# Attention whose values are TensorE's weights, with probabilities divided ahead of their transposition, in a hybrid attention and expert block

## The chip, the cores and the metric

The kernel runs on one core of a Trainium2 chip. Its time is that of one execution on the device, in microseconds (us), the median of several runs. One more execution is profiled, and all rows below come from it.

## The reference

One encoder block over 256 tokens of width 1024. Cut to what matters here:

```python
mod = silu(c) @ w_ada + b_ada                  # six vectors of 1024: shift, scale, gate, twice
h = rms_norm(x, g_attn_pre) * (1 + scale_a) + shift_a
proj = h @ w_in                                # q, k, v | q latent, kv latent, rope key | two gates of 1024
p = softmax(q @ k.T / 8 + bias, masked)        # 8 heads of 64: neighbourhood attention
o_na = p @ v
p = softmax((q_nope @ k_nope.T + q_rope @ k_rope.T) / sqrt(96))   # 8 heads: latent attention
o_mla = p @ v
merged = sigmoid(gate_na) * (o_na @ w_na_up) + sigmoid(gate_mla) * (o_mla @ w_mla_up)
x = x + gate_a * rms_norm(merged @ w_out, g_attn_post)
h = rms_norm(x, g_ffn_pre) * (1 + scale_f) + shift_f
y = experts(h)                                 # the best 4 of 32 for each token, weighted and summed
x = x + gate_f * rms_norm(y, g_ffn_post)
```

## The kernel before

The kernel is written out engine by engine: each engine has a queue of its own, in the order of its block of code, and waits on semaphores. Nothing plans the order but the code. Lists made ahead of the build (`front_jobs`, `front_units`) say in which order the banks of PSUM are filled and drained, by which engine, and in which order weights are loaded.

*Weights.* SyncE (SP) loads units of up to 1 MB into a ring. In the front part six slots go round, and a unit is loaded when the one six before it has been used; the queue is in order, so a load that waits holds back those behind it. A product with a weight unit is done in two parts (`split_product`, L1482): ScalarE copies the unit's high part (`make_hi`, L437, its instruction at L442), another engine subtracts that from the unit to make the low part (`make_lo`, L447, at L451), and PE multiplies both parts with the activations. For the gates POOL makes the low parts, for all others VectorE (DVE).

*Ahead of the attention.* Modulations 0 and 1, the norm and its transposition, the latent products, q, k and v, the normed latents, their products and the rotation of the decoupled part (`rope`, on POOL).

*Attention.* There are 16 turns, n = 0 to 15: two branches, two tiles of 128 tokens, four pairs of heads. In a turn PE transposes the probabilities of pair n (L1608), makes the scores of pair n+2 (`scores`, L1594), and multiplies the transposed probabilities of pair n with the values (L1618), the probabilities being its weights and 64 columns of values what moves. VectorE drains the scores (L1181, L1184), takes their maximum (L1187) and its negative (L1188). ScalarE takes the exponentials (`softmax`, L921) and copies the transposed probabilities (L931). In turns 2, 6, 10 and 14 PE also does the 48 products of one gate block (`two_tiles`), and in every turn VectorE adds a unit of a late modulation into `acc` (`ada_unit`, L1079), four units to each of modulations 2, 4, 3 and 5, whose rows PE then sums (`mod`, L1451) in turns 4, 8, 12 and 15. `start_acc` on POOL clears such an `acc` and starts the load of its bias row. Every fourth turn VectorE inverts the sums of eight heads and multiplies the attention's output with that (L1199, L1201). Behind the loop PE transposes the four outputs (L1628), and ScalarE and VectorE split them in two parts (`turned`) for the up products.

*Experts.* 32 steps, in pairs; weights come in units of 1 MB, and one PE product covers half of the array's columns, so that two run side by side. Each pair's outputs go back to the tokens by products of both tiles (`combine`, L1797, closed by a product with zeros, L1807), which VectorE adds to `out_acc` (`add_pair`, L1387).

*The end.* The last pair's sum, squares by ScalarE (`squares`, L852), the inverse root by POOL (`inverse_root`, L735 and L737), and VectorE's two output steps for each tile (L1438, L1439).

Of the kernel before, what the change touches and what calls it, by code (L numbers as in the profile page):

```python
# [27 lines left out]
P = 128  # L28
# [37 lines left out]
def front_jobs():  # L66
# [37 lines left out]
    for tt in range(TT):  # L104
        for g in range(2):
            job("act", "mqT", tt, g)
    job("dve", "s", 0)
    job("dve", "s", 1)
    for n in range(16):
        job("act", "pT", n)  # L110
        if n + 2 < 16:
            job("dve", "s", n + 2)
        if n % 4 == 3:
            job("dve", "o", n // 4)
        if n % 4 == 2:
            for tt in range(TT):
                job("dve", "gate", n // 4, tt)
        if n in MOD_AFTER:
            mod(MOD_AFTER[n])
    for a in range(4):  # L120
        job("dve", "oT", a)
# [24 lines left out]
MOD_AFTER = {4: 2, 8: 4, 12: 3, 15: 5}  # L146


def front_units():
# [5 lines left out]
    units += [("v", u, ("pe", ("v", 1))[u]) for u in range(2)]  # L155
    units += [("uq", u, ("pe", ("uq", 1, 1))[u]) for u in range(2)] + [("ukv", 0, ("ukv", 1, 1))]
    for n in range(16):
        units.append(("ada", ADA_LATE[n // 4], n % 4, "dve"))
        if n % 4 == 2:
            units += [("gate", n // 4, u, ("pe", ("gate", n // 4, 1))[u]) for u in range(2)]  # L160
# [36 lines left out]
def build(nc, x, c, w_ada, b_ada, g_attn_pre, g_attn_post, w_in, b_gate, na_rpb, q_norm_g, kv_norm_g,  # L197
# [9 lines left out]
    bank_last = {}  # L207
    for key, eng in jobs:
        seen[eng] += 1
        if key[0] == "o":  # L210
            bank = 6 + key[1] % 2
        else:
            bank, turn = turn % 6, turn + 1
        fills += key[0] != "o"
        table[key] = (fills, bank, bank_last.get(bank), eng, seen[eng])
        bank_last[bank] = key
    front_drains = dict(seen)

    with ExitStack() as ctx:
# [19 lines left out]
        mx = tile("mx", [P, 2, 2])  # L239
        nmx = tile("nmx", [P, 2, 2])  # L240
# [34 lines left out]
        o_sb = at("o_sb", A_G3, [P, 4, NA_W])  # L275
# [3 lines left out]
        oT = at("oT", A_MQK, [P, 8, TT * P], F32R)  # L279
        oT_lo = at("oT_lo", A_MQK + 8 * K, [P, 8, TT * P], F32R)  # L280
# [68 lines left out]
        front_hi, front_lo, front_lo_pool = sem("front_hi"), sem("front_lo"), sem("front_lo_pool")  # L349
# [15 lines left out]
        share_made = sem("share_made")  # L365
        places_turned, places_out, order_made, in_order, placed = (
# [80 lines left out]
        def make_lo(eng, *name):  # L447
# [4 lines left out]
                              ALU.subtract).then_inc(front_lo_pool if name[0] == "gate" else front_lo, 1)  # L452

        def made_lo(eng, *name):
            before = split_names[:split_names.index(name) + 1]
            gates_before = sum(u[0] == "gate" for u in before)
            if name[0] == "gate":
                eng.wait_ge(front_lo_pool, gates_before)
            else:
                eng.wait_ge(front_lo, len(before) - gates_before)  # L460
# [168 lines left out]
        def _(pool):  # L629
# [46 lines left out]

            for tt in range(TT):
# [12 lines left out]
            for i in range(2, 6):  # L690
                start_acc(i)
                if i == 2:

                    filled(pool, "hT", 0, 0)
                    pool.dma_start(gbc[:, 0, :], g_ffn_pre.to_broadcast([P, D])).then_inc(gain_pre_in, 16)
# [3 lines left out]
                if i == 4:  # L699
                    drained(pool, "mod", 2, 1)  # L700
                    pool.dma_start(gbc[:, 1, :], g_ffn_post.to_broadcast([P, D])).then_inc(gain_post_in, 16)
            for u in range(2):
                make_lo(pool, "gate", 3, u)
# [136 lines left out]
            pool.wait_ge(ms, 5)  # L840
            inverse_root(4, st[:, 48:50])
# [3 lines left out]
        def _(act):  # L845
# [69 lines left out]
            def softmax(n):  # L915
# [4 lines left out]
                for hh in range(2):  # L920
                    ins = act.activation(p_sb[:, n % 2, hh], s_sb[:, n % 2, hh], ACT.Exp,  # L921
                                         bias=nmx[:, n % 2, hh:hh + 1], accum_out=lsum[:, 2 * n + hh:2 * n + hh + 1])
                ins.then_inc(exps, 1)

            softmax(0)
            softmax(1)
            for n in range(16):
# [111 lines left out]
            act.wait_ge(comb_used, PAIRS)  # L1039
            act.wait_ge(u_made, NE)  # L1040
            squares([(out_acc[:, tt], (glu, lin)[tt][:].rearrange("p g n -> p (g n)"), D) for tt in range(TT)], 4)
# [3 lines left out]
        def _(dve):  # L1045
# [106 lines left out]
            for name in "kv":  # L1152
                for u in range(2):
                    make_lo(dve, name, u)
            for tt in range(TT):
                b = take(dve, "dve", "v", tt)
                dve.tensor_copy(v_na[:, tt], b[:]).then_inc(out_dve, 1)
            for tt in range(TT):
                b = take(dve, "dve", "cqT", tt)
                dve.tensor_copy(cT[:, 0:3, tt * P:(tt + 1) * P], b[:, 0:3 * P].rearrange("p (c t) -> p c t", c=3)).then_inc(out_dve, 1)  # L1160
            for tt in range(TT):
                for half in range(2):
                    b = take(dve, "dve", "uq", tt, half)
                    dve.tensor_copy(qm[:, tt, half * 384:(half + 1) * 384], b[:, 0:384]).then_inc(out_dve, 1)
            for tt in range(TT):
# [4 lines left out]
            def scores(n):  # L1170

# [766 lines left out]
```

## Time and profile before

| | |
|---|---|
| median of 3 runs | 1370.33 us (1370.33 to 1371.19) |
| the profiled execution | 1371.1 us |
| its span, first to last instruction | 1369.3 us |
| PE busy | 1239.2 us, 91% |
| VectorE, ScalarE, POOL busy | 39%, 24%, 16% |
| the chain that ended last | PE 82%, DVE 6%, DMA 5%, ACT 3% |

The profile page gives sums over the span, in which the expert stage has by far the largest part. For the front part one reads views of a stretch: busy time in a window, the instructions in order of time, and the chain of waits, which follows the last instruction back to what released it. Engines are PE, its weight loads PEld, DVE, ACT, POOL and the queue of SP. A busy PE is not a PE at its peak, as ends of products are modelled.

### The profile page before, as it was taken

To read this page: it belongs to the slowest core of one execution; us is meant where nothing else is said; L and a number is where in the kernel's file an instruction comes from. 1 tells how busy PE (TensorE), PEld (TensorE's weight loads), DVE (VectorE), ACT (ScalarE), POOL (GpSimd) and SP (SyncE) were. 2 spreads that over 40 slices of the span, in tenths; PEclk is the share of its full clock that TensorE was granted. 3 is DMA by queue.
4 is the path that set the end of the run, shared out by engine and by line. 5 is a ranking of instruction groups with operands and counts; after the bars stand their busy time and mean duration, and the time that the engine had idled before them with its cause. 6 is when DMAs were issued, how large, how long until landed. Compare 5 with 4: busy or idle time off the path is not lost.

```text
span 1369.3 us, 17487 instructions
## 1 busy us (share of the span) xinstructions
PE 1239.2 (91%) x5900; PEld 602.2 (44%) x5901; DVE 529.4 (39%) x625; ACT 335.4 (24%) x478; POOL 213.9 (16%) x371
## 2 busy tenths in 40 slices
PE   4899977686789999999999999999999999999993
PEld 1685655565623433333433434343433434343331
DVE  3453777664522332402223433222332404243333
ACT  1242233343212222211212222111222212121212
POOL 1322232311211112100102111010112101011000
PEclk9899788898589999999999999999999999999996
DMA  9854565645389999999799999988999999999993
GB/s 363 248 189 169 169 207 189 215 150 209 155 325 410 424 424 425 425 426 425 268 413 372 426 426 426 425 328 347 390 405 425 425 426 426 425 425 425 424 424 138
DMA packets 76262, 470.15 MB, mean 343 GB/s; under 512 B 7968, under 2 KB 8112, under 8 KB 25536
## 3 DMA queue, kind: packets, MB, share of 16 engines
q1 hardware_dynamic: 73408, 460.10, 83.6%
q0 software_dynamic: 2816, 9.55, 2.1%
q8 instruction: 24, 0.39, 0.1%
q14 instruction: 14, 0.11, 0.0%
HBM read 466.99 MB, written 2.62 MB: 343 GB/s over the span
## 4 chain that ended last, share of the span: by engine, by line
PE 82%; DVE 6%; DMA 5%; ACT 3%; issue 2%; SPq 1%; POOL 0%; DVEq 0%; ACTq 0%; POOLq 0%
PE bank L1738 35%; PE bank L1752 18%; PE bank L1498 10%; PE bank L1712 5%; DMA t_ring<-in_w 3%; PE bank L1797 3%; DMA t_ring<-in_w_ada 2%; PE bank L1767 1%; PE bank L1725 1%; PE bank L1618 1%; DVE t_nmx L1188 1%; SPq L569 1%; DVE a_acc L1079 1%; PE bank L1780 1%; PE bank L1594 1%
## 5 line engine op out<-in xcount | busy, mean ns | idle before, releaser
L1738 PE MATMUL bank<-t_ring,a_tok 128*64 128x512 f32 x1216 | 272.9, 597 | 2.5 <-DMA t_ring<-in_w 2.4
L1752 PE MATMUL bank<-t_ring,a_uT 128*64 128x512 f32 x1152 | 256.1, 597 | 14.2 <-issue 11.1
L1738 PE MATMUL bank<-a_more_ring,a_tok 128*64 128x512 f32 x1152 | 259.7, 600 | 0.0
L1369 DVE SCALAR_TENSOR_TENSOR a_ys_lo<-bank,a_share,a_ys_hi 64x512 fp32r<-64x512 f32 x128 | 90.5, 747 | 213.5 <-ACT a_ys_hi L1000 212.5
L1016 ACT ACTIVATE a_lin<-bank 128x512 f32<-128x512 f32 x64 | 38.3, 598 | 520.3 <-PE bank L1738 514.9
L1738 PEld LDWEIGHTS bank<-t_ring,a_tok 128*64 128x64 f32 x1216 | 85.3, 137 | 171.4 <-issue 171.3
L1752 PEld LDWEIGHTS bank<-t_ring,a_uT 128*64 128x64 f32 x1152 | 82.0, 137 | 174.6 <-issue 174.6
L1399 DVE TENSOR_SCALAR a_glu<-bank 128x512 f32<-128x512 f32 x64 | 41.8, 689 | 284.2 <-PE bank L1738 284.2
L1738 PEld LDWEIGHTS bank<-a_more_ring,a_tok 128*64 128x64 f32 x1152 | 78.9, 137 | 152.2 <-issue 152.0
L1000 ACT ACTIVATE a_ys_hi<-bank,a_share 64x512 fp32r<-64x512 f32 x128 | 80.5, 677 | 224.1 <-PE bank L1752 223.3
L804 POOL COPY a_pick<-a_which_e 128x1 f32 (+1 forms) x32 | 8.2, 256 | 622.9 <-PE bank L1738 605.6
L1498 PE MATMUL bank<-t_ring_lo,a_hT 128*128 128x512 f32 (+1 forms) x288 | 92.5, 401 | 3.6 <-DVE a_mT_lo L1126 1.9
L1387 DVE TENSOR_TENSOR a_out_acc<-bank,a_out_acc 128x1024 f32<-128x1024 f32 x32 | 37.7, 1220 | 76.0 <-PE bank L1807 76.0
L1712 PE MATMUL bank<-a_sel,a_xs_hi 128*128 128x128 f32 x304 | 61.7, 286 | 3.3 <-issue 3.3
L1498 PEld LDWEIGHTS bank<-t_ring_lo,a_hT 128*128 128x128 f32 x288 | 56.7, 201 | 16.3 <-DVE a_hT_lo L1126 2.1
L1712 PE MATMUL bank<-a_sel,a_xs_lo 128*128 128x128 f32 x304 | 60.6, 282 | 0.0
L442 ACT ACTIVATE t_ring_lo<-t_ring 128x2048 fp32r<-128x2048 f32 (+2 forms) x25 | 46.7, 1880 | 38.5 <-PE bank L1498 38.5
L1712 PEld LDWEIGHTS bank<-a_sel,a_xs_hi 128*128 128x128 f32 x304 | 48.0, 199 | 16.0 <-issue 16.0
L790 POOL TENSOR_SCALAR a_wsel<-t_con,a_scW 128x128 f32<-128x128 f32 x64 | 50.1, 794 | 2.9 <-POOL a_scW L765 2.9
L1377 DVE TENSOR_REDUCE a_share<-bank 128x4 f32<-128x1024 f32 x16 | 19.6, 1225 | 78.6 <-PE bank L1780 78.6
L451 DVE TENSOR_TENSOR t_ring_lo<-t_ring,t_ring_lo 128x2048 fp32r<-128x2048 f32 (+2 forms) x17 | 38.0, 2252 | 28.7 <-ACT t_ring_lo L442 28.7
L1712 PEld LDWEIGHTS bank<-a_sel,a_xs_lo 128*128 128x128 f32 x304 | 48.1, 199 | 0.0
(265 smaller groups left out, 1306.6 us busy)
## 6 DMA issues: line engine op xcount, KB each, us to landing
t_ring<-in_w SPq DMA_DIRECT2D x256, 1024.0 KB, 15.2
a_more_ring<-in_w SPq DMA_DIRECT2D x128, 1024.0 KB, 16.2
t_ring<-in_w_ada SPq DMA_DIRECT2D x24, 1024.0 KB, 5.2
t_ring<-in_w_in SPq DMA_DIRECT2D x14, 1024.0 KB, 5.4
t_ring<-in_w_out SPq DMA_DIRECT2D x4, 1024.0 KB, 4.9
a_gates<-in_b_gate POOLq DMA_DIRECT2D x2, 1024.0 KB, 6.5
t_ring<-in_w_na_up SPq DMA_DIRECT2D x2, 1024.0 KB, 4.9
t_ring<-in_w_mla_up SPq DMA_DIRECT2D x2, 1024.0 KB, 4.9
```

The source lines that it names most:

```text
L442: act.activation(hi_of(*name)[:, 0:n], unit_at(*name)[:, 0:n], ACT.Copy).then_inc(front_hi, 1)
L451: eng.tensor_tensor(lo_of(*name)[:, 0:n], unit_at(*name)[:, 0:n], hi_of(*name)[:, 0:n].bitcast(F32), ALU.subtract).then_inc(front_lo_pool ...
L790: ins = pool.tensor_scalar(wsel[:, tt, :, x], slots, scW[:, x, tt:tt + 1], scW[:, x, TT + tt:TT + tt + 1], ALU.is_equal, ALU.mult)
L1000: act.activation(ys_hi[rows, g, part], ps[4 + g][rows, :], ACT.Copy, scale=share[rows, g, part:part + 1]).then_inc(ys_act, 1)
L1016: act.activation(lin[:, g].rearrange("p (j k q) -> p j k q", j=2, k=2), pairs[:, 1, g], ACT.Copy).then_inc(lin_raw, 1)
L1369: dve.scalar_tensor_tensor(ys_lo[rows, g, part], ps[4 + g][rows, :], share[rows, g, part:part + 1], ys_hi[rows, g, part].bitcast(F32), ALU ...
L1399: dve.tensor_scalar(glu[:, g].rearrange("p (j k q) -> p j k q", j=2, k=2), pairs[:, 0, g], LIMIT, None, ALU.min).then_inc(glu_made, 1)
L1498: last_product = pe.matmul(b, lhs, rhs, start=(whole[0] and which == 0 and i == 0 and part == 0), stop=(whole[1] and which == 1 and i == c ...
L1712: ins = pe.matmul(target[:, cc * P:(cc + 1) * P], src[:, tt, k], sel[:, tt, g].rearrange("p x s -> p (x s)"), start=(i == 0 and tt == 0), ...
L1738: ins = pe.matmul(ps[2 * g + c // 2][h * HALF:(h + 1) * HALF], tok[:, g, k, x], w[:, c * BANK:(c + 1) * BANK], start=False, stop=(k == KD ...
L1752: ins = pe.matmul(ps[4 + g][rows * HALF:(rows + 1) * HALF], uT[:, g, 2 * (blk // 2) + k, blk % 2], w[:, k, part * BANK:(part + 1) * BANK], ...
L1797: pe.matmul(ps[4 + 2 * tt + part][:], wT[:, g, part, tt], rows[:, g, part], start=(g == 0 and i == 0 and not with_b2), stop=(i == 1), skip ...
```

## The change

In the attention, the division by the softmax sums moves ahead of the transposition: VectorE inverts the two sums of a pair, and ScalarE multiplies its probabilities with that. Scores are drained with the opposite sign, and their minimum takes the place of the negated maximum. The product with the values has the values as weights, on one half of the array's columns for each head of the pair, and the 128 transposed probabilities move; its output is already transposed, and is split in two parts straight from its bank in turns 7, 8, 12 and behind the loop. Each turn takes a quarter of a gate's products, ahead of the product with the values. VectorE makes the low parts for the gates, and ScalarE their high parts in other turns. Modulation 2 goes ahead of the attention; the other late ones are summed in turns 4, 9 and 14. At the end, the last pair is combined tile by tile, and each tile has its own square, root and output.

```diff
-MOD_AFTER = {4: 2, 8: 4, 12: 3, 15: 5}
+MOD_AFTER = {4: 4, 9: 3, 14: 5}
+OUT_AFTER = {7: 0, 8: 1, 12: 2}
+ADA_AT = [n for n in range(14) if n not in MOD_AFTER]
...
+    units += [("ada", 2, u, "dve") for u in range(4)]
     units += [("uq", u, ("pe", ("uq", 1, 1))[u]) for u in range(2)] + [("ukv", 0, ("ukv", 1, 1))]
+    units += [("gate", 0, 0, "pe"), ("gate", 0, 1, ("gate", 0, 1))]
...
@@ POOL
+            start_acc(2)
...
-                if i >= 3:
-                    for u in range(2):
-                        make_lo(pool, "gate", i - 3, u)
...
@@ ScalarE
+            make_hi(act, "gate", 0, 0)
...
-                                         bias=nmx[:, n % 2, hh:hh + 1], accum_out=lsum[:, 2 * n + hh:2 * n + hh + 1])
+                    ins = act.activation(p_sb[:, n % 2, hh], s_sb[:, n % 2, hh], ACT.Exp, scale=-1.0,
+                                         bias=least[:, n % 2, hh:hh + 1], accum_out=lsum[:, 2 * n + hh:2 * n + hh + 1])
...
+            def divide(n):
+                act.wait_ge(inv_made, n + 1)
+                for hh in range(2):
+                    ins = act.activation(p_sb[:, n % 2, hh], p_sb[:, n % 2, hh], ACT.Copy, scale=linv[:, 2 * n + hh:2 * n + hh + 1])
+                ins.then_inc(divided, 1)
...
                 if n + 2 < 16:
                     softmax(n + 2)
-                if n % 4 < 2:
-                    make_hi(act, "gate", n // 4, n % 4)
+                if n % 4 == 0:
+                    make_hi(act, "gate", n // 4, 1)
+                if n % 4 == 2 and n < 12:
+                    make_hi(act, "gate", n // 4 + 1, 0)
+                if n + 2 < 16:
+                    divide(n + 2)
+                if n in OUT_AFTER:
+                    a = OUT_AFTER[n]
+                    turned(oT, 4 * (a // 2), a % 2, "o", a)
...
+            turned(oT, 4, 1, "o", 3)
             make_hi(act, "up", 0, 0)
             make_hi(act, "up", 0, 1)
-            for a in range(4):
-                turned(oT, 4 * (a // 2), a % 2, "oT", a)
...
@@ VectorE
+            for u in range(2):
+                ada_unit(2, u)
...
+            for u in range(2, 4):
+                ada_unit(2, u)
...
+            make_lo(dve, "gate", 0, 0)
...
-                link(dve.tensor_reduce(mx[:, n % 2], s_sb[:, n % 2], AX, ALU.max))
-                dve.tensor_scalar(nmx[:, n % 2], mx[:, n % 2], -1.0, None, ALU.mult).then_inc(negmax, 1)
+                dve.tensor_reduce(least[:, n % 2], s_sb[:, n % 2], AX, ALU.min).then_inc(negmax, 1)
+
+            dve.wait_ge(gain_post_in, 16)
+            mod_drain(2)
+            def invert(n):
+                dve.wait_ge(exps, n + 1)
+                dve.reciprocal(linv[:, 2 * n:2 * n + 2], lsum[:, 2 * n:2 * n + 2]).then_inc(inv_made, 1)
...
             for n in range(16):
                 if n + 2 < 16:
                     scores(n + 2)
-                ada_unit(2 + n // 4, n % 4)
...
+                if n % 4 == 0:
+                    make_lo(dve, "gate", n // 4, 1)
+                if n % 4 == 2 and n < 12:
+                    make_lo(dve, "gate", n // 4 + 1, 0)
+                if ada_at(n):
+                    ada_unit(*ada_at(n))
+                if n + 2 < 16:
+                    invert(n + 2)
+                if n % 4 >= 2:
+                    tt = n % 4 - 2
+                    b = take(dve, "dve", "gate", n // 4, tt)
...
+                if n in OUT_AFTER:
+                    a = OUT_AFTER[n]
+                    turned(oT, oT_lo, 4 * (a // 2), a % 2, "o", a)
...
@@ PE
+            def gate_part(n):
+                g, u, tt = n // 4, n % 4 // 2, n % 2
+                b = bank("gate", g, tt) if u else open_bank(pe, "gate", g, tt)
+                split_product(("gate", g, u), [b[:]], lambda nb, i, part, w: (h_parts[part][:, 4 * u + i, tt * P:(tt + 1) * P], w[:, i]),
+                              (u == 0, u == 1), tt == 1)
+
+            mod(2)
             scores(0)
             scores(1)
             for n in range(16):
-                pe.wait_ge(exps, n + 1)
+                pe.wait_ge(divided, n + 1)
...
                     scores(n + 2)
+                gate_part(n)
                 drained(pe, "pT", n)
...
-                        ins = pe.matmul(o[:, hd * 64:(hd + 1) * 64], pT[:, n % 2, 2 * hh + kc], vv[:, kc, hd * 64:(hd + 1) * 64], start=(kc == 0), stop=(kc == 1))
+                        ins = pe.matmul(o[hh * 64:(hh + 1) * 64, hp * P:(hp + 1) * P], vv[:, kc, hd * 64:(hd + 1) * 64], pT[:, n % 2, 2 * hh + kc],
+                                        start=(kc == 0), stop=(kc == 1), skip_group_check=True)
...
-            for a in range(4):
-                drained(pe, "o", a)
-                b = open_bank(pe, "oT", a)
-                for cc in range(4):
-                    ins = pe.transpose(b[:, cc * P:(cc + 1) * P], o_sb[:, a, cc * P:(cc + 1) * P], ident)
-                ins.then_inc(full_f, 1)
...
+                    for tt in range(TT):
+                        products(0, tt)
+                        many(count, lambda: products(1, tt))
+                        pe.matmul(ps[5 + 2 * tt][:, 0:2], zero[:], zero[:, 0:2], start=False, stop=True, skip_group_check=True).then_inc(last_rows, 1)
```

## Rows read from the trace of the kernel before

**Rows 1.** Busy time by stretch: start:end, length, PE, PEld, DVE, ACT, POOL, clock, DMA, GB/s.
```profile
172.00:184.00 12.00, 5.37 (x25) 4.47 (x25) 11.76 (x11) 6.00 (x10) 6.75 (x3) 0.66 0.44 133
...
1000.00:1280.00 280.00, 276.24 (x1374) 114.08 (x1372) 93.52 (x106) 64.21 (x85) 38.02 (x72) 1.00 1.01 425
```
**Rows 2.** Chain of waits through the attention: start, length, what.
```profile
127.71 0.64 PE bank L1594 x2
...
175.81 2.96 DVE t_nmx L1188
...
184.19 12.08 PE bank L1498 x48
...
267.06 2.99 PE bank L1451 x4
...
273.39 5.85 PE bank L1498 x24
```
**Rows 3.** Timeline of the attention: start, length, instructions [idle before <-releaser].
```profile
162.00 0.60 PE L1608 MATMUL bank<-t_con,a_p_sb 128*128 128x128 f32 x4
...
164.02 0.69 DVE L1181 SCALAR_TENSOR_TENSOR a_s_sb<-bank,a_tab 128x512 f32<-128x512 f32 x1 [1.12 <-PE bank L1594]
...
165.54 2.60 DVE L1079 SCALAR_TENSOR_TENSOR a_acc<-t_ring,t_st,a_acc 128x1024 f32<-128x1024 f32 x2
165.67 0.51 ACT L921 ACTIVATE a_p_sb<-a_s_sb,t_nmx 128x256 f32<-128x256 f32 x1 [2.37 <-DVE t_nmx L1188]
...
166.66 0.57 ACT L931 ACTIVATE a_pT<-bank 128x512 f32<-128x512 f32 x1
...
168.17 0.20 DVE L1199 RECIPROCAL t_linv<-t_lsum 128x8 f32<-128x8 f32 x1
...
172.25 1.89 ACT L442 ACTIVATE t_ring_lo<-t_ring 128x2048 fp32r<-128x2048 f32 x1
...
174.23 4.51 POOL L451 TENSOR_TENSOR t_ring_lo<-t_ring,t_ring_lo 128x2048 fp32r<-128x2048 f32 x1 [2.22 <-ACT t_ring_lo L442]
...
264.95 1.10 PE L1618 MATMUL bank<-a_v_m,a_pT 128*128 128x64 f32 x8 [0.75 <-ACT a_pT L931]
...
274.14 4.48 DVE L451 TENSOR_TENSOR t_ring_lo<-t_ring,t_ring_lo 128x2048 fp32r<-128x2048 f32 x2
```
**Rows 4.** Timelines of VectorE and POOL ahead of the attention.
```profile
106.50 0.69 DVE L1157 COPY a_v_na<-bank 128x512 f32<-128x512 f32 x1 [5.75 <-PE bank L1498]
...
115.35 2.49 DVE L1164 COPY a_qm<-bank 128x384 f32<-128x384 f32 x4 [6.29 <-PE bank L1553]
...
124.59 2.48 DVE L1168 COPY a_mkT<-bank 96x512 f32<-96x512 f32 x4 [6.75 <-PE bank L1577]
...
67.72 0.22 POOL L670 TENSOR_TENSOR a_rope_s<-a_lat,t_con 128x16 f32<-128x16 f32 x1 [23.94 <-ACT a_lat L879]
...
121.53 0.45 POOL L675 TENSOR_TENSOR a_qm<-a_rope_s 128x128 f32<-128x128 f32 x1
```
**Rows 5.** DMA issues on the page: count, KB each, median us to landing.
```profile
t_ring<-in_w_in SPq DMA_DIRECT2D x14, 1024.0 KB, 5.4
```
**Rows 6.** Chain of waits at the end.
```profile
1302.03 1.94 PE bank L1752 x8
...
1351.06 3.75 PE bank L1797 x8
1354.81 0.53 PE bank L1807 x2
...
1356.50 1.23 DVE a_out_acc L1387
...
1357.75 1.06 ACT a_glu L852
...
1360.34 0.73 POOL t_st L737
...
1365.03 1.22 DVE a_y_out L1439
```

More of the change, by code:

```diff
@@ L112, in front_jobs @@
             job("dve", "s", n + 2)
[L113 to L117, printed above, removed]
+        if n % 4 >= 2:
+            job("dve", "gate", n // 4, n % 4 - 2)
+        if n in OUT_AFTER:
+            job("dve", "o", OUT_AFTER[n])
         if n in MOD_AFTER:
             mod(MOD_AFTER[n])
-    for a in range(4):
-        job("dve", "oT", a)
+    job("dve", "o", 3)
     for br in range(2):
@@ L207, in build @@
     bank_last = {}
+    late_mods = [("mod", v, half) for v in MOD_AFTER.values() for half in range(2)]
     for key, eng in jobs:
@@ L211, in build @@
             bank = 6 + key[1] % 2
-        else:
-            bank, turn = turn % 6, turn + 1
+        elif key[0] == "gate":
+            bank = 4 + key[2]
+        else:
+            attention = key[0] in ("s", "pT") or key in late_mods
+            bank, turn = turn % (4 if attention else 6), turn + 1
         fills += key[0] != "o"
@@ L451, in make_lo @@
             eng.tensor_tensor(lo_of(*name)[:, 0:n], unit_at(*name)[:, 0:n], hi_of(*name)[:, 0:n].bitcast(F32),
-                              ALU.subtract).then_inc(front_lo_pool if name[0] == "gate" else front_lo, 1)
+                              ALU.subtract).then_inc(front_lo, 1)
         def made_lo(eng, *name):
[L455 to L460, printed above, removed]
+            eng.wait_ge(front_lo, split_names.index(name) + 1)
         def filled(eng, *key):
@@ L1213, in _ @@
                     else:
[L1214 removed]
+                        dve.wait_ge(gain_post_in, 32)
                     mod_drain(MOD_AFTER[n])
[L1216 to L1217 removed]
+            turned(oT, oT_lo, 4, 1, "o", 3)
             make_lo(dve, "up", 0, 0)
@@ L1421, in sweep @@
                 result(NE, 0)
-                add_pair(PAIRS - 1)
+                for tt in range(TT):
+                    dve.wait_ge(last_rows, TT * r + tt + 1)
+                    ins = dve.tensor_tensor(out_acc[:, tt], psum[:, (4 + 2 * tt) * BANK:(6 + 2 * tt) * BANK], out_acc[:, tt], ALU.add)
+                    if not tt:
+                        ins.then_inc(first_rows_added, 1)
+                ins.then_inc(comb_used, 1)
             def more_positions():
@@ L1501, in split_product @@
                             last_product.then_inc(full_f, 1)
-                if not whole[1]:
+                if not whole[1] and last_use:
                     last_product.then_inc(pe_used, 1)
@@ L1807, in combine, with last_combination, products @@
                     pe.matmul(ps[7][:, 0:2], zero[:], zero[:, 0:2], start=False, stop=True, skip_group_check=True).then_inc(comb_full, 1)
+                def last_combination(count):
+                    pe.wait_ge(ys_act, 4 * (r * NE + NE))
+                    pe.wait_ge(ys_dve, 4 * (r * NE + NE))
+                    pe.wait_ge(wT_made, r * PAIRS + PAIRS)
+                    def products(g, tt):
+                        for part in range(2):
+                            for i, rows in enumerate((ys_hi, ys_lo)):
+                                pe.matmul(ps[4 + 2 * tt + part][:], wT[:, g, part, tt], rows[:, g, part], start=(g == 0 and i == 0), stop=(i == 1), skip_group_check=True)
+                    for tt in range(TT):
+                        products(0, tt)
+                        many(count, lambda: products(1, tt))
+                        pe.matmul(ps[5 + 2 * tt][:, 0:2], zero[:], zero[:, 0:2], start=False, stop=True, skip_group_check=True).then_inc(last_rows, 1)
                 if r:
```

103 lines of the change are left out of this document (51 added, 52 removed).

## The prediction

> **What bounds the kernel now.** I read the table of stretches first. The expert stage keeps the DMA engines full (share 1.01, 425 GB/s from 1000 to 1280 us) [rows 1]. It takes the same bytes whatever happens ahead of it, so what the front part gains or loses should move the whole expert stage with it, one for one. Then I read the chain of waits through the attention. It starts with the first scores at 127.71, and the next stage (the up products) starts at 273.39 [rows 2]. In between PE has little to do: of 172 to 184 it is busy for 5.37 of 12 us, much of it at the lower level (granted clock 0.66), VectorE for 11.76 [rows 1]. So each group of four head pairs is one solid block of 48 gate products, 12.08 us, and three slow steps in which PE waits for VectorE and ScalarE [rows 2]. Part of VectorE's time there is no work: a negation of 128x2 numbers took 2.96 us [rows 2], because a POOL subtraction of 4.51 us was running beside it [rows 3]; it ended as POOL did. Last I read the end, after the last expert: products, sum, squares, root and output follow one another with one engine at work at a time [rows 6].
>
> **The change, part by part.** Names: R is the drain of a pair's scores and its minimum, EXP its two exponentials, INV the new reciprocal, DIV the new division, T the transposes, S the scores, G a quarter of a gate's products, PV the product with the values, HI and LO the two parts of a gate's weight unit, ADA one modulation unit on VectorE.
>
> *Ahead of the loop.* Four ADA go into two idle times of VectorE, two into 5.75 us and two into 6.29 us [rows 4]; two take 2 x 2.63 = 5.3 us (from 165.54 to 168.17 [rows 3]), so they just fit. One LO (4.48 / 2 = 2.24 us [rows 3]) goes into the 6.75 us ahead of the copies of the rotated keys [rows 4]. If a fit fails, the excess comes onto the path, at most 1 us for each. Beside LO a POOL instruction may be held, and POOL then turns the queries; it was done at 121.98, so with 2.24 more at 124.2, still ahead of the keys' copies at 124.59, and the queries' transposes come behind those of the keys [rows 4]. The clearing of modulation 2's row passes POOL's first rotation, ahead of which POOL was idle for 23.94 us [rows 4]: 0. On SP four w_ada loads pass those of w_uq and w_ukv. The second w_uq load now waits for the values' last product, about 107.4 (the first copy of two tiles started at 106.50 [rows 4], and I put the second 0.9 later); with 5.4 us to landing [rows 5] it is there at 112.8. The copies of what it gives began at 115.35 [rows 4]; I put the need for it 0.8 ahead, at 114.6. So 0, with 1.8 us to spare, and past that one for one. Modulation 2's two products come onto the path before S: 2.99 us for such a pair partly at the lower level [rows 2], half of that all at the upper; I take 1.9.
>
> *Start of the loop.* S at 127.71 + 1.9 = 129.6. From T to R it is 2.0 us (162.00 to 164.02 [rows 3]), of which T is 0.6, so S to R is 1.4: 131.0. Two R of 1.44 each (164.02 to 165.54 less the negation, which goes): 133.9. EXP 0.99 (165.67 to 166.66): 134.9. DIV is not in the trace: two halves can't take less than the one copy of 0.57, and hardly more than EXP's 0.99; I take 0.75, being nearer a copy. T at 135.7. From there to R 2.0 us, up to twice that at the lower level, where the clock has been at this place; I take 3.5: VectorE's turn n=0 begins at 139.2.
>
> *The loop.* After the change VectorE's own order sets the pace. LO moves to VectorE from POOL. In even turns ScalarE's HI stands behind EXP, EXP needs R, and LO needs HI, all of the same turn; so VectorE idles for EXP and HI in each of these. An even turn is R 1.44 + EXP 0.99 + HI 1.85 + LO 2.24 + ADA 2.63 + INV 0.24 and two handoffs of some 0.06 (as from 174.14, the end of ScalarE's copy, to 174.23) = 9.5; an odd one R 1.44 + ADA 2.63 + INV 0.24 = 4.3 [all rows 3]. Seven of each, n = 0 to 13: 96.7. Turns 4 and 9 have no ADA: -5.3; in turn 9 EXP then shows: +1.0. Six gate drains of 0.69: +4.1. The drains of modulation 4: +1.3. Three turned outputs, which wait for DIV 0.75 and ScalarE's copy 0.57 and then take 0.69, once behind a gate drain: +5.5. Sum 103.3, to 242.5. Then DIV, pT 0.57, PV, modulation 5's products, T 0.6, G and PV of the last pair. G is 12.08 / 4 = 3.0. PV is not in the trace in its new shape: above stands the old 1.10 [rows 3]; below, eight passes of 512 columns that go two by two on array halves took 1.94 [rows 6], so 128 columns some 0.49; I take 0.7. Together 0.75 + 0.57 + 0.7 + 1.9 + 0.6 + 3.0 + 0.7 = 8.2: 250.7.
>
> PE must keep up in that. From INV to the next even turn's R it has DIV 0.75 + pT 0.57 + PV 0.7 + T and S 2.0 = 4.0 us, while VectorE has 4.3 to do. All at the upper level it costs nothing; all at the lower PV, T and S add 2.7 and are late by 2.4, in six turns: 0 to 14. Behind a block of G the rows show the upper level (T in 0.60 at 162.00 [rows 3]), and PE now never goes without G for longer than about 7 us; I take 0.5 each: +3. So the last PV ends at 253.7, and not at 264.95 + 1.10 = 266.05 [rows 3]: **-12.3**.
>
> *Between attention and up.* The separate transposes of the outputs and modulation 5 leave; from the last PV to the up products it was 273.39 - 266.05 = 7.3 us [rows 2]. Now ScalarE's turned copy 0.57 and the first up unit's HI 1.85, put behind it, are last: 2.5. The sigmoid of the gates, behind two HI, then comes nearer to the later up parts; I take 1.0 for that, between 0 and 2: **-3.8**.
>
> *The end.* Products of tile 0 alone, 3.75 / 2, with the closing product 0.53 and 0.2 for the second branch: tile 0 at 1353.7, tile 1 at 1356.3. Its sum 1.23: 1357.5. Tile 0's square and root meanwhile: 1353.7 + 1.23 + 1.06 + 0.1 + 0.25 + 0.73 + 0.1 = 1357.2, in time. Tile 1's end 1357.5 + 2.2 = 1359.7, inside tile 0's two output steps. Four steps of 1.24: 1362.5, not 1366.25 [rows 6]: **-3.7**. Between 2.5 and 4.5.
>
> Sum -19.8. Against the profiled execution's 1371.1 (span 1369.3 and 1.8 around it) that is 1351.3; the runs' median is 0.8 lower, 1370.33, so 1350.5. I say 1351.
>
> PV alternates between whole-array and half-array work, 32 changes in all. The expert chain shows the four transposes beginning at the very end of the half-array products, 1302.03 + 1.94 [rows 6]: a change costs there at most the running out of the last product. The Trainium skill (TensorEngine Tiling (Array Packing), Key Properties) says that changing the tiling mode, not just the tile, drains TensorE, which speaks against PV on halves inside a stream of other work. [...]
>
> **The rivals.**
> *PE late in every even turn* (the 0 to 14 above near 11, by lower clock and PV's changes of shape): the 0.66 of [rows 1] speaks for it, the steady G against. Some 8 to 10 us more: 1360.
> *The seven waits for HI are hidden:* 7 x 2.9 = 20 us less, 1331. VectorE's large share in 172 to 184 speaks for an order that is just full; the written order of both queues speaks against.
> *The gain is hidden anyway:* the expert stage waits for its weights, so only the end's 3.7 stays: 1367. For it the full DMA [rows 1]; against it that the first weights' slots are freed by the front's own last stages, and come free earlier.
> *Slower: PE becomes the bound at the lower level.* T, S, G and PV cost 0.6 + 1.4 + 3.0 + 0.7 = 5.7 at the upper level, 11.4 at the lower; 16 turns and three modulations of 1.9 then take 194 from 135.7, and even with PE idle nowhere the time is 1371 + (329 - 266) - 7.5, or 1427. It decides where the mean turn passes 7.8 us: 16 x 7.8 + 12 = 137, at which the last PV is 7.5 later than now. That takes some four tenths of the work at the lower level; at half of it 16 x 8.6 + 12 = 150, and the time is 1383. Against it: in the trace a gate's 48 products took 12.08 us, 0.25 each, so that nearly all of such a block ran at the upper level [rows 2], and G now comes in every turn.
> *The halves don't work side by side* (the change not doing what it says): PV stays at 1.1, 0.4 x 6 at most, 1353, within the forecast's own range.
>
> **How the numbers follow.** Forecast 0.55 (own range 1346 to 1357); PE late 0.20; HI hidden 0.06; gain hidden 0.05; PE the bound 0.10; something that brings it back to no change 0.04. The range leaves out HI hidden, PE the bound and the return to no change, 0.20 together: 1342 to 1368. A measurement tells 0.2% here, 2.7 us: faster 0.86, same 0.04, slower 0.10.
>
> **What would show it.** VectorE idle in each even turn ahead of LO, released by ScalarE's HI, some 2.9 us; even and odd turns near 9.5 and 4.3; no idle POOL subtraction in the loop; the last PV near 254 and the up products some 2.5 us behind; the last output step ending 11.5 us after the last combination's first product, not 15.2. Wrong would be: VectorE waiting for PE's scores in most even turns, or up products that start after 265.

## The result

The changed kernel takes 1351.51 us (median of 4 runs, 1350.86 to 1352.06), the kernel before beside it 1370.76 (1370.33 to 1371.59): a ratio of 0.9854, 95% interval 0.9839 to 0.9869. The profiled execution took 1351.84. Its span is 1349.8, where that of before was 1369.3. The forecast was 1351. The 19.5 us between the two spans lie in these places (PV is the product with the values, as in the prediction):

| | forecast | measured |
|---|---|---|
| end of the last PV | 253.7, -12.3 | 252.50, -13.6 |
| from there to the up products and through them | -3.8 | -3.4 |
| expert stage | 0 | +0.3 |
| the end | -3.7 | -2.8 |

The first number of a row below is its start, the second its length. The chain of waits of the changed kernel, where it answers to [rows 2] and [rows 3]:

```profile
251.89 0.61 PE bank L1678 x8
...
253.01 1.91 ACT t_ring_lo L460
...
255.06 7.19 PE bank L1548 x24
...
262.34 1.93 ACT t_ring_lo L460
...
268.21 1.87 PE bank L1548 x7
```

PV ends at 252.50, one high part follows, and the up products start at 255.06, 2.56 later (7.3 before). The second branch's start at 268.21 is 13.15 behind that of the first. In the chain of before it was 285.19 - 273.39 = 11.80, so 1.35 is given back. It isn't the sigmoid of the gates that does it. That was over at 261.66, and ScalarE then waited 0.67 us more for PE (1.16 before) until it could make the next high part, at 262.34. What grew is the block of PE's 24 products ahead of that: 7.19 us, and 5.85 before [rows 2]. The granted clock in it was 0.79, where it had been 1.00; behind 2.59 us of idle time its first products ran at the lower level:

```profile
255.62 0.63 PE L1548 MATMUL bank<-t_ring_lo,a_oT_lo 128*128 128x512 f32 x1
```

In the kernel before such a product took 0.39 to 0.40 there. From the second branch on the expert stage only moves forward with what lies ahead of it: from the second branch's first up product to the last combination's first product it takes 1065.87 us before (285.19 to 1351.06) and 1066.19 after (268.21 to 1334.40).

The loop in the timeline of VectorE (in brackets the idle time ahead of an instruction, and what ended it): an even turn, an odd one, and the turn that was the worst of all.

```profile
139.06 0.69 DVE L1218 SCALAR_TENSOR_TENSOR a_s_sb<-bank,a_tab 128x512 f32<-128x512 f32 x1 [4.29 <-PE bank L1644]
139.79 0.69 DVE L1224 TENSOR_REDUCE t_least<-a_s_sb 128x2 f32<-128x512 f32 x1
143.44 2.29 DVE L469 TENSOR_TENSOR t_ring_lo<-t_ring,t_ring_lo 128x2048 fp32r<-128x2048 f32 x1 [2.96 <-ACT t_ring_lo L460]
145.65 2.60 DVE L1110 SCALAR_TENSOR_TENSOR a_acc<-t_ring,t_st,a_acc 128x1024 f32<-128x1024 f32 x2
148.28 0.17 DVE L1230 RECIPROCAL t_linv<-t_lsum 128x2 f32<-128x2 f32 x1
148.37 0.69 DVE L1218 SCALAR_TENSOR_TENSOR a_s_sb<-bank,a_tab 128x512 f32<-128x512 f32 x1
...
152.33 0.17 DVE L1230 RECIPROCAL t_linv<-t_lsum 128x2 f32<-128x2 f32 x1
...
214.45 0.69 DVE L1221 TENSOR_SCALAR a_s_sb<-bank 128x512 f32<-128x512 f32 x1 [3.92 <-PE bank L1644]
...
244.40 0.17 DVE L1230 RECIPROCAL t_linv<-t_lsum 128x2 f32<-128x2 f32 x1
```

V(0), VectorE's turn n = 0, begins at 139.06 (forecast 139.2). The even turn lasts from 139.06 to 148.37, 9.31 (9.5), and within it VectorE idles 2.96 us for ScalarE's HI. The odd turn lasts to 152.50, 4.13 (4.3). Grouped by line, the idle time ahead of LO is the largest of VectorE's in the stretch 128 to 252 (behind the bars: busy time and mean ns, then idle time before):

```profile
L469 DVE TENSOR_TENSOR t_ring_lo<-t_ring,t_ring_lo 128x2048 fp32r<-128x2048 f32 x7 | 16.0, 2293 | 20.7 <-ACT t_ring_lo L460 20.7
...
L1218 DVE SCALAR_TENSOR_TENSOR a_s_sb<-bank,a_tab 128x512 f32<-128x512 f32 x8 | 5.5, 687 | 5.3 <-PE bank L1644 5.3
L1221 DVE TENSOR_SCALAR a_s_sb<-bank 128x512 f32<-128x512 f32 x8 | 5.5, 682 | 4.8 <-PE bank L1644 4.8
```

Seven times 2.96. The idle time for scores, which is PE's lateness, is in the last two rows: of its 10.1 us 4.29 stand ahead of V(0) and some 0.7 ahead of the first scores of all; 5.1 fall on three even turns (0.29, 0.90, 3.92). The largest, at 214.45, has its own reason in PE's timeline:

```profile
171.30 1.98 PE L1501 MATMUL bank<-a_acc,t_con 128*128 128x512 f32 x4
...
207.63 1.12 PE L1678 MATMUL bank<-a_pT,a_v_m 128*64 128x128 f32 x8 [4.28 <-ACT a_pT L952]
208.68 3.78 PE L1501 MATMUL bank<-a_acc,t_con 128*128 128x512 f32 x4
```

Modulation 4's products took 1.98 us at 171.30, modulation 3's the same work 3.78 at 208.68. PE had sat idle for 4.28 us just before, and PV, 0.66 us at the upper level, took 1.12 here: the lower level. Between 172 and 184 the granted clock was now 1.00, where [rows 1] had 0.66.

The end, in the timeline:

```profile
1339.52 1.22 DVE L1469 TENSOR_TENSOR a_out_acc<-bank,a_out_acc 128x1024 f32<-128x1024 f32 x1 [1.29 <-PE bank L1877]
1339.56 0.23 POOL L849 TENSOR_SCALAR t_st<-t_st 128x1 f32<-128x1 f32 x1 [88.30 <-ACT a_glu L1071]
1339.87 0.58 POOL L851 TENSOR_TENSOR t_st<-t_st,t_minus_half 128x1 f32<-128x1 f32 x1
1340.78 1.06 ACT L1071 ACTIVATE a_lin<-a_out_acc 128x1024 f32<-128x1024 f32 x1 [1.31 <-DVE a_out_acc L1469]
1341.20 1.29 DVE L1488 SCALAR_TENSOR_TENSOR a_out_acc<-a_out_acc,t_st,a_gf 128x1024 f32<-128x1024 f32 x1 [0.46 <-DVE a_out_acc L1469]
...
1342.02 0.55 POOL L849 TENSOR_SCALAR t_st<-t_st 128x1 f32<-128x1 f32 x1 [1.56 <-ACT a_lin L1071]
1342.52 1.23 DVE L1489 TENSOR_TENSOR a_y_out<-a_out_acc,a_res 128x1024 f32<-128x1024 f32 x1
1342.65 1.53 POOL L851 TENSOR_TENSOR t_st<-t_st,t_minus_half 128x1 f32<-128x1 f32 x1
...
1344.22 1.28 DVE L1488 SCALAR_TENSOR_TENSOR a_out_acc<-a_out_acc,t_st,a_gf 128x1024 f32<-128x1024 f32 x1 [0.47 <-POOL t_st L851]
```

Tile 1's sum is done at 1340.74, 6.34 behind the first product (forecast 6.5). Then four steps should follow without a gap; there are two gaps, 0.46 and 0.47. The second is POOL's root of tile 1: its two instructions took 0.55 and 1.53, where those of tile 0 took 0.23 and 0.58. Each of the two ended only behind the VectorE step that it had begun beside: at 1342.57 against 1342.49, and at 1344.18 against 1343.75. Tile 0's two ran beside VectorE's sum, which reads one of its inputs from PSUM. What fills the 0.46 ahead of the first step the trace doesn't show, since tile 0's root was done at 1340.45; it stays open.

### The profile page after: what moved, and what is told of

The parts are those of the page before. It is cut to its first block, busy times and chain, and to the rows that moved or that the text cites. A ratio compares the mean times of both kernels' runs of the same rounds, so it can differ in the third digit from the quotient of the medians.

```text
span 1349.8 us, 17488 instructions
## 1 busy us (share of the span) xinstructions
PE 1232.0 (91%) x5886; PEld 590.3 (44%) x5887; DVE 517.6 (38%) x625; ACT 349.7 (26%) x510; POOL 181.1 (13%) x365
## 4 chain that ended last, share of the span: by engine, by line
PE 81%; DVE 6%; DMA 5%; ACT 3%; issue 2%; SPq 1%; POOL 0%; POOLq 0%; ACTq 0%; DVEq 0%
PE bank L1791 36%; PE bank L1805 18%; PE bank L1548 8%; PE bank L1765 5%; DMA t_ring<-in_w 4%; PE bank L1850 3%; DMA t_ring<-in_w_ada 2%; PE bank L1820 1%; PE bank L1778 1%; DVE a_acc L1110 1%; ACT t_ring_lo L460 1%; SPq L582 1%; PE bank L1644 1%; PE bank L1833 1%; PE bank L1501 1%
## 5 line engine op out<-in xcount | busy, mean ns | idle before, releaser
L1548 PE MATMUL bank<-t_ring_lo,a_hT 128*128 128x512 f32 (+1 forms) x288 | 98.1, 413 | 3.6 <-DVE a_mT_lo L1157 1.9
L469 DVE TENSOR_TENSOR t_ring_lo<-t_ring,t_ring_lo 128x2048 fp32r<-128x2048 f32 (+2 forms) x25 | 56.3, 2265 | 53.7 <-ACT t_ring_lo L460 53.7
## 6 DMA issues: line engine op xcount, KB each, us to landing
t_ring<-in_w SPq DMA_DIRECT2D x256, 1024.0 KB, 15.2
```

The lines of the kernel that those rows point to most:

```text
L469: eng.tensor_tensor(lo_of(*name)[:, 0:n], unit_at(*name)[:, 0:n], hi_of(*name)[:, 0:n].bitcast(F32), ALU.subtract).then_inc(front_lo, 1)
L1548: last_product = pe.matmul(b, lhs, rhs, start=(whole[0] and which == 0 and i == 0 and part == 0), stop=(whole[1] and which == 1 and i == c ...
```

## The experiments

All are made from the changed kernel, three of them with LO on POOL as well. The kernel before, run beside them, had medians of 1370.9 to 1372.3 us, so the times of different experiments compare to some 1.5 us. The theory: VectorE's written order sets the pace of the loop, with LO waiting for HI in the even turns, and the quarters of G fill PE's time beside it. Its rival: PE sets the pace. A second question is whether POOL would have been the better place for LO.

**LO one turn later.**

```diff
-                if n % 4 == 0:
+                if n % 4 == 1:
                     make_lo(dve, "gate", n // 4, 1)
-                if n % 4 == 2 and n < 12:
+                if n % 4 == 3 and n < 12:
                     make_lo(dve, "gate", n // 4 + 1, 0)
```

> Edit: VectorE makes each gate's low part one turn after ScalarE's high part, instead of in the same turn. Nothing else changes. Theory A (VectorE's order sets the pace, and its seven waits of 2.96 us for the high part are idle time on the path): these waits go; VectorE's two turns then take 10.5 us instead of 13.5, which is 20.7 us over seven pairs, but PE has some 10.3 us to do in two turns and becomes nearly as slow, with its modulations on top: the time is 1332 to 1342, most likely 1337, and VectorE then waits for PE's scores in many turns. Theory B (PE and the hand-overs DIV, pT, PV, T, S are the real bound, and VectorE's waits only fill time that PE needs anyway): within 4 us of the changed kernel, 1348 to 1352.

Measured: 1337.8 us (1334.73 to 1340.37), ratio to before 0.9763 (0.9747 to 0.978). VectorE's waits between 138 and 240 (in total, times, the longest):

```profile
DVE a_s_sb L1218 <- PE bank L1644: 8.1, 3, 4.3
DVE a_oT_lo L1157 <- ACT a_oT L879: 4.7, 4, 1.6
DVE a_mod L1132 <- PE bank L1501: 4.1, 1, 4.1
...
DVE t_ring_lo L469 <- ACT t_ring_lo L460: 1.0, 1, 1.0
```

The wait for HI is gone from the loop (the 1.0 that is left belongs to the first up unit, behind the loop). By the medians the kernel is 13.7 us faster than the changed one, by the two profiled executions, of which this one is its kernel's fastest, 17.1. In the traces VectorE's time from V(0) to the last INV shrank by 18.5 of the 20.7 us. Of the 2.2 that stayed, 1.3 are more waiting for PE's scores and modulations and 0.7 waits for loads; behind the last INV 1.4 are lost again, where modulation 5's products took 2.87 us in the chain, and 1.91 in the changed kernel. PE was now busy for 74.78 of the 78 us from 140 to 218. So the waits for HI set the pace, and behind them PE is next.

**LO back on POOL.** The gates' LO in POOL's block, with a semaphore of its own.

```diff
@@ VectorE
-            make_lo(dve, "gate", 0, 0)
...
-                if n % 4 == 0:
-                    make_lo(dve, "gate", n // 4, 1)
-                if n % 4 == 2 and n < 12:
-                    make_lo(dve, "gate", n // 4 + 1, 0)
@@ POOL
+            make_lo(pool, "gate", 0, 0)
             for i in range(3, 6):
+                if i == 5:
+                    make_lo(pool, "gate", 0, 1)
+                    make_lo(pool, "gate", 1, 0)
+                    make_lo(pool, "gate", 1, 1)
                 start_acc(i)
...
+            for g in range(2, 4):
+                for u in range(2):
+                    make_lo(pool, "gate", g, u)
```

> Edit: the low parts of the gates go back to POOL, the rest stays as changed. Theory A: VectorE's turns fall to 4.1 us each, and PE with some 5.1 us a turn is the bound: 1330 to 1340. It holds only if POOL's 4.5 us subtraction does not stop what VectorE now has to do (drains, minima, accumulations, reciprocals of two columns). Theory C (what the trace of before showed at the negation, VectorE held until POOL's subtraction ends, meets other small instructions of VectorE too): seven times 2 to 3.5 us come back, and the time is 1345 to 1355. Theory B, as above, 1348 to 1352.

Measured: 1332.15 us (1331.17 to 1334.36), ratio 0.9721 (0.9705 to 0.9738), the lowest median of all, and in theory A's range. So POOL was the better place: moving LO to VectorE, in the turn of its HI, cost about as much as the whole change gained. VectorE's modulation units pay for POOL's LO, in the timeline:

```profile
155.98 4.59 POOL L469 TENSOR_TENSOR t_ring_lo<-t_ring,t_ring_lo 128x2048 fp32r<-128x2048 f32 x1 [7.97 <-ACT t_ring_lo L460]
157.11 0.69 DVE L1230 SCALAR_TENSOR_TENSOR a_s_sb<-bank,a_tab 128x512 f32<-128x512 f32 x1 [0.83 <-PE bank L1652]
157.83 0.69 DVE L1236 TENSOR_REDUCE t_least<-a_s_sb 128x2 f32<-128x512 f32 x1
158.44 4.54 DVE L1123 SCALAR_TENSOR_TENSOR a_acc<-t_ring,t_st,a_acc 128x1024 f32<-128x1024 f32 x2
163.01 0.17 DVE L1242 RECIPROCAL t_linv<-t_lsum 128x2 f32<-128x2 f32 x1
```

ADA began at 158.44 beside LO and took 4.54, not 2.60: the excess of 1.94 is the time until POOL was done (160.57), less about 0.2. The drains and minima beside the same LO took their usual 0.69. Over the loop the twelve ADA took 40.9 us in place of 31.2, so 9.7 were lost in this way. The Trainium skill (SBUF — State Buffer, SBUF: two separate sides) describes an exclusive lock between VectorE and POOL, held for a whole instruction, which a VectorE instruction with two inputs in SBUF takes part in. The trace agrees: ADA and the output steps of the end have two such inputs, and are slowed by POOL or slow it; the drain from PSUM, at 0.69, isn't. Two inputs aren't the only way to be held: the negation of [rows 2] has one, and ended with POOL's subtraction. The loss stays off the path here, for PE is busy for 74.32 of the 78 us from 140 to 218, at a granted clock of 0.96 (in the changed kernel 68.08 at 0.86):

```profile
140.00:218.00 78.00, 74.32 (x382) 53.10 (x381) 60.73 (x70) 46.22 (x102) 30.95 (x9) 0.96 0.52 189
```

**Part of LO on each.** If VectorE's held units set the pace in that kernel, to take three of POOL's LO away should pay.

```diff
@@ VectorE, on the kernel with LO on POOL; POOL makes none of these three
+                if n % 4 == 3 and n < 12:
+                    make_lo(dve, "gate", n // 4 + 1, 0)
                 if ada_at(n):
                     ada_unit(*ada_at(n))
```

> The changed kernel with LO of five of the gates' eight units on POOL, as in the kernel with all LO on POOL, and of the other three on VectorE one turn after their HI, as in the kernel with LO a turn later. Theory A (in the kernel with all LO on POOL, TensorE is busy for 5.9 of 6 us from 140 to 218 at the upper level, so it sets the pace there): VectorE is freed of some 3 x 2 us in which POOL held its modulation units, and pays 3 x 2.24 us for LO; neither comes onto the path: 1330.5 to 1334, as that kernel's 1332.15. Theory B (VectorE's held modulation units set the pace): the two sums nearly cancel for three units, but LO in an odd turn lies in a wait of VectorE: 1326 to 1329.

Measured: 1333.91 us (1332.42 to 1336.09), ratio 0.9716 (0.9685 to 0.9748). The same as with all LO on POOL, within what can be told, and in theory A's range. The traces agree: from V(0) to the last INV VectorE takes 84.8 us here and 85.0 with all LO on POOL. (The 5.9 of 6 us that theory A starts from holds for ten of the thirteen stretches from 140 to 218; the mean is 5.7.) VectorE's held time and POOL's 4.5 us are both beside PE's work.

**The quarters of G put back into blocks.**

```diff
@@ VectorE
-                if n % 4 >= 2:
-                    tt = n % 4 - 2
+                for tt in range(TT if n % 4 == 3 else 0):
...
@@ PE
-                gate_part(n)
+                for part in range(n - 3, n + 1 if n % 4 == 3 else n - 3):
+                    gate_part(part)
```

> The changed kernel, with the four quarters of a gate's products issued together in every fourth turn (3, 7, 11, 15), and its two drains there, as blocks of 12 us; all else as changed. Theory A: the gain in the loop needs the quarters, since a block stands ahead of PV and of the next T and S, and scores run only two pairs ahead. A turn with a block takes T 0.6 + S 1.0 + G 12.1 + PV 0.7 = 14.4 and about 0.6 around it, 15, where an odd turn took 4.1: three times +10.9, and the last block +9, sum +42; the other turns stay as VectorE's order sets them, or lose up to 2 us each at TensorE's lower level. Time 1390 to 1410, slower than the kernel before. Theory B: the quarters are not what counts, VectorE's order sets the pace in any case and PE has room: 1349 to 1355.

Measured: 1387.32 us (1386.51 to 1387.56), ratio 1.0117 (1.01 to 1.0133), slower than the kernel before. The direction is theory A's and the time a little below its range; but for most of it the chain shows another mechanism than the one that it named:

```profile
166.21 1.93 ACT t_ring_lo L461
...
168.16 2.29 DVE t_ring_lo L470
...
193.85 5.60 PE bank L1548 x24
199.46 5.17 DMA t_ring<-in_w_ada
...
275.44 11.16 PE bank L1548 x48
```

It isn't the scores that come late: VectorE's waits for them are 11.0 us, and 10.1 in the changed kernel. A gate's units keep their places in the ring of weights, and among the split parts, until their block runs. HI of a later unit waits for that (166.21), or a modulation unit of VectorE, whose load is issued only then (199.46) and lands 5.17 us later. VectorE's eight waits ahead of LO (seven in the loop, one behind it) rose from 21.8 us in all to 43.8. The last PV starts at 286.60, 34.7 later than in the changed kernel, though V(0) is 0.6 earlier. 24.4 lie between V(0) and the last INV, and are nearly all such waits; that is where the theory had three turns that grow by 10.9. Another 10.9 lie behind the last INV, where the last block stands on the path (275.44): this part is the theory's "the last block +9".

**The same blocks, on the kernel with LO on POOL.**

> As the one with the gates' products in blocks, and the gates' LO on POOL again, so that of the change in the loop there are left the values as weights, the division ahead of the transposes and the modulations between. Theory A: three turns of 5.5 to 6.5 and one of 15 for a group, 33 us, 132 for four, as against 92 from VectorE's turn 0 to the last PV with quarters: 1364 to 1376, so that the loop by itself gives next to nothing and the quarters carry its gain. Theory B: 1331 to 1340.

Measured: 1375.81 us (1371.44 to 1380.19), ratio 1.003 (1.0016 to 1.0045). It is in theory A's range, at its upper end. Of the loop's change the values as weights, the division ahead and the moved modulations are still in it, and it is no faster than before. Here too most of the cost is the ring's (in total, times, the longest wait):

```profile
DVE a_acc L1124 <- DMA t_ring<-in_w_ada: 38.1, 3, 15.8
```

So as the loads are ordered here the loop's gain needs the quarters, by the ring's time above all and by PE's behind the last INV. These two kernels don't show what the rest of the change would give with blocks in their old turns 2, 6, 10 and 14, or with an order of loads made for blocks. Nor does any experiment take out the values as weights, or the division ahead, alone: what each is worth by itself is not shown.

**Modulation 3 a turn later.**

```diff
-MOD_AFTER = {4: 4, 9: 3, 14: 5}
+MOD_AFTER = {4: 4, 10: 3, 14: 5}
```

> The changed kernel with modulation 3's products behind turn 10 in place of 9, and a modulation unit in turn 9 in place of 10. Theory A: in turn 10 VectorE waited 3.9 us for its scores because modulation 3's products ran at the lower level (3.78 us, not 1.98) behind 4.28 us in which PE was idle; behind turn 10 they stand behind a quarter of gate products, and two to three us go: 1347.5 to 1349.5. Theory B: the wait belongs to the turn without a modulation unit, in which VectorE is early; wherever that turn is, VectorE then waits for PE, and the time stays within 1 us of 1351.5.

Measured: 1348.37 us (1345.66 to 1350.49), ratio 0.9833 (0.9811 to 0.9854). The interval overlaps that of the changed kernel, but the trace is plain: the products of modulations 4 and 3 run at the upper level, all eight; VectorE has no idle time ahead of the scores of turns 10 and 11; and the last PV starts at 247.48, not 251.89, of which 0.4 is there at V(0) already. Theory A holds.

```profile
L1501 PE MATMUL bank<-a_acc,t_con x8: 592/592/697, 172.2 to 217.3; 128*128 128x512 f32 x8
```

**The same line, on the kernel with LO on POOL.**

> The kernel with the gates' LO on POOL, with modulation 3's products behind turn 10 in place of 9. Theory A: there TensorE had no idle time ahead of these products (592 to 697 ns each, the upper level), so there is nothing to win: within 2 us of 1332.15. Theory B: the turn without a modulation unit costs by itself (VectorE waits for TensorE's scores behind it): 2 to 4 us less where the turn is an even one, 1328 to 1330.

Measured: 1337.36 us (1336.17 to 1338.85), ratio 0.9747 (0.9718 to 0.9776). By the medians that is 5.2 us more than without the move, by the ratios 3.6, and their intervals overlap. Both theories miss. In the traces the last PV starts at 235.42 and not at 231.42. Of these 4.0 us 1.0 is there at V(0) already, 1.3 comes in the turns up to the last INV, and 1.7 behind it. That last part can be read. In both kernels PE waits 2.83 us ahead of the PV of turn 14, and then come modulation 5's products; first with LO on POOL, then with modulation 3 moved too:

```profile
225.62 0.66 PE L1686 MATMUL bank<-a_pT,a_v_m 128*64 128x128 f32 x8 [2.83 <-ACT a_pT L965]
226.21 1.98 PE L1509 MATMUL bank<-a_acc,t_con 128*128 128x512 f32 x4
```
```profile
227.94 0.66 PE L1686 MATMUL bank<-a_pT,a_v_m 128*64 128x128 f32 x8 [2.83 <-ACT a_pT L965]
228.52 3.22 PE L1509 MATMUL bank<-a_acc,t_con 128*128 128x512 f32 x4
```

The same idle time, but 3.22 us in place of 1.98: after such a wait the level isn't settled by the wait alone. This is 1.2 of the 1.7. The other parts have no single cause that the traces show, and stay open.

**The old end.** The last pair is combined as the others are, with one root for both tiles.

```diff
-                        last_combination(flag(pair_i, NE - 1))
+                        combine(PAIRS - 1, NE, flag(pair_i, NE - 1))
...
-            for tt in range(TT):
-                pool.wait_ge(ms, 5 + tt)
...
+            pool.wait_ge(ms, 5)
+            inverse_root(4, st[:, 48:50])
...
```

> Edit: the last pair combined, squared, rooted and put out for both tiles together, as before; the attention stays as changed. By the two traces the end from the last combination's first product to the last output step takes 15.2 us before and 12.4 after: this kernel should be 2.8 us slower than the changed one, 1354.3, and its attention the same to 0.3 us. If the end's gain were an accident of the one trace, the time stays at 1351.5.

Measured: 1354.28 us (1352.66 to 1355.82), ratio 0.9881 (0.9864 to 0.9897): 2.8 more than the changed kernel by the medians, as expected; the intervals overlap. The trace shows a smaller difference. Its end takes 14.3 us (1333.27 to 1347.60), and the changed kernel's 12.4. The eight products that open it took 2.89 us, where they took 3.75 in the kernel before [rows 6]:

```profile
1333.27 2.89 PE bank L1838 x8
...
1341.37 0.23 POOL t_st L742
...
1341.67 0.73 POOL t_st L744
```

They ran for the most part at the upper level here (one takes 0.39 to 0.40 us), and at the lower one (0.63) in both other traces. With 3.75 for them this end would be 15.2 us. So the new end is shown to be shorter by some 2 to 2.8 us, the upper figure with equal clock. From V(0) to the last PV the two kernels agree to 0.2 us. In this end POOL works alone, and its root takes 0.23 and 0.73.

**One half after the other.**

```diff
-                for kc in range(2):
-                    for hh in range(2):
+                for hh in range(2):
+                    for kc in range(2):
```

> Edit: the four products with the values in another order, both of one head (one array half) and then both of the other, instead of changing halves each time. If halves work side by side only where neighbours in the queue are on different halves, a product block goes from 0.59 us to some 0.9 to 1.0, 16 times; PE is late for VectorE in only a few turns, so the time grows by 1 to 3 us, to 1352.5 to 1354.5. If the halves did not work side by side anyway, or if order doesn't matter, blocks stay at 0.59 and the time at 1351.5.

Measured: 1350.03 us (1349.07 to 1351.6), ratio 0.9844 (0.9827 to 0.986). PV stays at 0.66:

```profile
155.76 0.66 PE L1678 MATMUL bank<-a_pT,a_v_na 128*64 128x128 f32 x8
```

The order of issue makes no difference that can be told here; the rise that the first theory wanted didn't come. That the halves do work side by side the lengths show: modulation 4's four passes of 512 columns on the whole array took 1.98, some 0.12 for 128 columns, so eight passes of 128 one after the other would take about 1.0 (an estimate from that row).

## Why the prediction came out as it did

*What bounds the kernel now*: held. The expert stage takes the same time to within 0.3 us, so the front's gain is the kernel's.

*Ahead of the loop, and its start*: held, within 0.2 us at V(0). The POOL instruction beside LO was held, as it allowed for: one of the rotation's took 2.48 us in place of 0.45, and POOL was done at 123.89, where 124.2 was forecast.

*The loop*: the mechanism was right, and the experiments with LO a turn later and on POOL show it by taking it away. Its terms: the wait for HI 20.7 for 7 x 2.9; even and odd turns 0.2 shorter each; DIV 0.81 to 0.91 for 0.75, and PV 0.66 for 0.7. From V(0) to the last INV VectorE took 244.57 - 139.06 = 105.5, where 103.3 + 3 were forecast.

*PE's lateness, +3*: this step failed in its shape. It was taken as 0.5 in each of six turns. It was next to nothing in most, and 3.92 in one, where modulation 3's products ran at the lower level behind an idle PE. The sum, 5.1, was small enough for the shorter turns to hide it. "PE now never goes without G for longer than about 7 us" was no ground for the upper level: here PE was idle for 4.28 us, and fell to the lower one. The kernel with modulation 3 a turn later shows what it cost, some 3 us (3.1 by the medians).

*Between attention and up*: the copy and the high part were 2.56 for 2.5. The 1.0 taken for the sigmoid met its size (1.35, within its bounds of 0 to 2) by luck: the sigmoid was over 0.67 us ahead of the high part, and the loss is PE's first up products at the lower level, 7.19 us in place of 5.85.

*The end, -3.7*: mis-sized, -2.8. The products, both sums and tile 0's root came as forecast. "Tile 1's end 1357.5 + 2.2, inside tile 0's two output steps" is the failing term: from the end of the sum to that of the root it was 1344.18 - 1340.74 = 3.44. POOL's 0.25 and 0.73 were taken from [rows 6], where VectorE is idle; now it is at work, and POOL's root took 0.55 and 1.53. The prediction knew this from [rows 2, 3], where the negation ended as POOL's subtraction did, and did not carry it to the end. The 0.46 ahead of the first step, whose cause is open, is the other half of what is missing: the last step ended 12.4 us behind the first product, not 11.5.

*The total* came within 1 us of the forecast partly by luck: the last PV was 1.3 us earlier than forecast, and the up products, the expert stage and the end 0.4, 0.3 and 0.9 later.

*The change of tile form*: T took 0.59 us in the chain directly behind PV, and 0.44 directly behind a modulation's products on the whole array:

```profile
157.07 0.59 PE bank L1678 x8
157.66 0.59 PE bank L1667 x4
...
171.37 1.91 PE bank L1501 x4
173.29 0.44 PE bank L1667 x4
```

The difference of 0.15 has the direction of the Trainium skill's rule (TensorEngine Tiling (Array Packing), Key Properties: changing the tiling mode drains TensorE). Only 0.06 of it is length of T, which takes 0.66 and 0.60 in the timeline; the rest is how far its record overlaps the one ahead of it, whose end is modelled. That the tile form is its cause is argued, not shown.

*The rivals*: PE late in every even turn: no, in three. HI hidden: no, but the kernels with LO a turn later and on POOL take that wait away; its price was 1331, and they took 1337.8 and 1332.15. The gain hidden: no. PE the bound at the lower level: no; with the waits for HI gone PE does become the bound, but mostly at the upper level (granted clock 0.96 from 140 to 218 with LO on POOL). The break-even in that rival is a little low: 16 x 7.8 + 12 from 135.7 ends 6.5 us later than now, not 7.5. The halves not side by side: no, PV took 0.66.

## What to carry to other kernels

When a wait in a loop is written into two queues (here LO behind the HI of the same turn), count it as a whole, and then ask whether one turn's distance would remove it: two short lines were worth 13.7 us, and the old engine for that work 19.4. A long block of one engine's work also keeps its buffers; cut into quarters it gives the buffers back early. Of the 34.7 us that blocks cost here, some two thirds were waits for buffers, and a third the last block itself. A duration from a row holds for the company it had there: POOL's 0.73 was 1.53 beside VectorE's work on SBUF. And a term that comes out at its size need not be right: look at what released the instruction, as with the high part that was put down to the sigmoid.

## What was not expected of the hardware

The granted clock after a wait isn't a matter of the wait alone: behind the same idle 2.83 us the same four products took 1.98 us in one kernel and 3.22 in another, and 3.78 in the one with part of LO on each engine. In the changed kernel itself PV took 1.12 behind 3.27 us of idle time at 191.02, and 0.66 behind the same 3.27 at 225.30. What does settle it stays open.
